# Router logits from the sums ahead of the normalisation, and the moves that go with it

## The chip, the cores and the metric

The kernel runs on one core of a Trainium2 chip. The metric is the device time of one execution in microseconds (us); the time of a kernel is the median of several runs. Beside the timed runs one execution was recorded by the hardware profiler; its trace gives the rows below.

## The reference

256 tokens of width 1024 go through two layers of a first block and one layer of a second, all in fp32. In short:

```python
# first block, layer 0 and layer 1
h = x @ w_in                       # layer 0: gated linear recurrence, layer 1: stick-breaking attention
mixed = concat(sequence_mix(h), memory_attention(h, mem @ w_mem_kv))
x = layer_norm(ALPHA * x + mixed @ w_o) * ln_mix_g + ln_mix_b
# mixture of experts: 4 groups of 4 experts, top 1 group, top 2 experts inside it
logits_g = x @ w_group + b_group             # 4 columns
logits_e = x @ w_router + b_router           # 16 columns
gates = softmax(logits_g)[group] * top2(softmax(logits_e[group]))
y = sum_e gates_e * (silu(x @ w_gate_e) * (x @ w_up_e)) @ w_down_e
x = layer_norm(ALPHA * x + y) * ln_ffn_g + ln_ffn_b
# second block
x = layer_norm_2(ALPHA_2 * x + forgetting_attention(x))
u, g = split(x @ ffn_w_up); x = layer_norm_2(ALPHA_2 * x + (gelu(conv3(g)) * u) @ ffn_w_down)
out = x + sigmoid(x @ ple_w_gate + ple_b_gate) * (p @ ple_w_proj)
```

`layer_norm` takes the mean from each row, divides by the root of variance plus 1e-5, multiplies by a gain and adds a bias. With s the sums ahead of the normalisation, m and r their mean and reciprocal deviation, g and b gain and bias, a logit is `r * (s @ (g * w) - m * sum(g * w)) + sum(b * w) + bias`: the logits can be had from s, given the products of the weights with g and b.

## The kernel before

The 256 tokens are two blocks of 128. All weights are read in 186 halves of 1 MB, in one fixed order, through a ring of four places (`raw`, `RING` = 4). SP issues a half's load as soon as VectorE has split the half four before it (`put`, L293). ScalarE rounds each half to the reduced type fp32r (`w_hi`, L1392), VectorE subtracts and keeps the rest (`w_lo`, L1826), and both may run up to three halves (`AHEAD`) in front of TensorE, which counts a used half by `half_used`. Activations are split in the same way (`xt_hi`, `xt_lo`; `mt_hi`, `mt_lo`), so a product is three passes (L599). Every engine's program is a list written out by hand; the order on an engine is the order of its lines, and semaphores join the engines.

**Opening.** SP loads the first half of the weights, then the second, then x in two column halves. TensorE transposes x (`turn`, L687, transposes at L695), ScalarE and VectorE split it, and `fm_half` makes the first products. ScalarE begins with six small loads, the router weights among them (`small_w`).

**Layer 0.** Halves A_F (3), A_Q (3), then `A_HALVES` from A_IG on: there the products of each half alternate with steps of the recurrence (`a_step`, L734). Each step's inputs come from VectorE and ScalarE (L1936 to L1967), and VectorE splits the halves between its parts of the steps (`split_to`, L1991 and L1995 ahead of the loop).

**Router.** `project` (L837) puts `mixed @ w_o` into PSUM, `norm` (L2062) makes sums, statistics, scale (L2087) and shift (L2092) for one block after the other, POOL gives the reciprocal deviation. `turn_block` (L699) transposes the normalised block, ScalarE and VectorE split it, and `logits_of` (L884) makes 16 passes whose result has experts as rows; ScalarE copies it, and `logits_back` (L895) turns it back to tokens as rows. `route` (L2157) on VectorE chooses the group (`first_of`, up to L2142), TensorE counts with it (`counted`), VectorE derives each token's place (L2178 to L2180, `load_max`, semaphore `placed`), makes the permutation `perm` (`place`, L2148) and weighs the experts (L2184 to L2208).

**Experts.** All engines read `load_max` (`value_load`) and branch on it (`If load > FAST_LIMIT`): if no group has more than 128 tokens, the tokens are gathered by group, two groups at a time (`gather`, L950: transposes of `perm` at L955, then 32 products with `mt_hi` and `mt_lo`, the split of the rounded x). `gates_of` picks the gates of the gathered rows. `group` (L1005 on TensorE) runs `gate_up`, `turn_h` (L1039) and `down` for four experts; VectorE's `hidden` (L2243) multiplies by the gate and its `spl` splits the next halves in between. `start_sums` (L904) puts x into the banks that take the experts' output.

**Attention and feed-forward of the second block.** SP loads p into `mixed` after `fox_taken` has reached 8 (L386), that is after VectorE's last rest of the attention's output, and only then the gains, the gate's bias and the first up-weights. TensorE makes the product PP of p inside the projection's end and leaves it in PSUM.

**End.** After the last norm `gate_tile` makes four tiles of 128 x 512; VectorE adds the bias (L2511), ScalarE takes the sigmoid, VectorE multiplies with PP in PSUM (L2518) and adds x (L2519), SP writes each tile.

## Time and profile before

| | |
|---|---|
| median of 3 timed runs | 1021.54 us (1020.36 to 1026.35) |
| the profiled execution | 1019.63 us |
| its span from first to last instruction | 1017.9 us |
| mean granted TensorE clock | 0.991 of full speed |
| busy: TensorE products | 974.3 us, 96% of the span |
| busy: TensorE weight loads, beside them | 844.7 us, 83% |
| busy: VectorE | 715.7 us, 70% |
| busy: ScalarE | 548.3 us, 54% |
| busy: GpSimd | 28.0 us, 3% |
| DMA | 205.86 MB, mean 202 GB/s |
| chain that ended last, by engine | TensorE 75%, VectorE 10%, ScalarE 5%, DMA 5%, issue 3% |

How to read it: an engine is busy while an instruction of it executes; shares are means over stages with different limits. "Issue" is time in which the engine waited for nothing that the trace shows, such as reading a value and branching. The chain is followed back from the last instruction, at each step to what released it. In a timeline row the bracket tells how long the engine was idle before the instruction and what released it.

### The profile page before, as it was taken

To read this page: it belongs to the slowest core of one execution; us is meant where nothing else is said; L and a number is where in the kernel's file an instruction comes from. 1 tells how busy PE (TensorE), PEld (TensorE's weight loads), DVE (VectorE), ACT (ScalarE), POOL (GpSimd) and SP (SyncE) were. 2 spreads that over 40 slices of the span, in tenths; PEclk is the share of its full clock that TensorE was granted. 3 is DMA by queue.
4 is the path that set the end of the run, shared out by engine and by line. 5 is a ranking of instruction groups with operands and counts; after the bars stand their busy time and mean duration, and the time that the engine had idled before them with its cause. 6 is when DMAs were issued, how large, how long until landed. Compare 5 with 4: busy or idle time off the path is not lost.

```text
span 1017.9 us, 15179 instructions
## 1 busy us (share of the span) xinstructions
PE 974.3 (96%) x5898; PEld 844.7 (83%) x5898; DVE 715.7 (70%) x865; ACT 548.3 (54%) x603; POOL 28.0 (3%) x65
## 2 busy tenths in 40 slices
PE   8989999899999999998899999999998999999987
PEld 7978988788788788877788888689976999998876
DVE  4688877788798874628689789845655766565574
ACT  4665644377677644554577677434552454454431
POOL 5000010000000000000000000000000000000000
PEclk9999999999999999999999999999999999999999
DMA  9643326199899944422399799646307755555611
GB/s 317 207 162 129 125 74 203 57 330 364 298 312 358 361 157 151 150 84 82 107 353 357 256 335 373 246 142 190 125 1 238 225 189 165 190 181 170 244 42 42
DMA packets 151700, 205.86 MB, mean 202 GB/s; under 512 B 6736, under 2 KB 122960, under 8 KB 151632
## 3 DMA queue, kind: packets, MB, share of 16 engines
q1 hardware_dynamic: 150768, 204.24, 59.7%
q8 instruction: 45, 0.74, 0.3%
q10 hardware_dynamic: 864, 0.70, 0.2%
q14 instruction: 23, 0.19, 0.1%
HBM read 203.86 MB, written 1.05 MB: 201 GB/s over the span
## 4 chain that ended last, share of the span: by engine, by line
PE 75%; DVE 10%; ACT 5%; DMA 5%; issue 3%; SPq 1%; POOL 0%; DVEq 0%; ACTq 0%
PE psum L599 73%; DVE w_lo L1826 4%; DMA raw<-in_w_up 3%; ACT w_hi L1392 2%; DVE xt_lo L1843 1%; ACT xt_hi L1392 1%; ACT arena L1392 1%; DMA x_res<-in_x 1%; DMA raw<-in_ffn_w_up 1%; DVE stats L2074 1%; PE psum L704 1%; DVE x_res L2092 1%; ACT mt_hi L1392 1%; PE psum L1039 1%; DVE x_res L2069 0%
## 5 line engine op out<-in xcount | busy, mean ns | idle before, releaser
L1826 DVE TENSOR_TENSOR w_lo<-raw,w_hi 128x2048 fp32r<-128x2048 f32 x184 | 418.2, 2287 | 72.5 <-ACT w_hi L1392 68.6
L1392 ACT ACTIVATE w_hi<-raw 128x2048 fp32r<-128x2048 f32 (+1 forms) x186 | 354.1, 1906 | 126.3 <-PE psum L599 56.9
L599 PE MATMUL psum<-xt_hi,w_hi 128*128 128x256 f32 x704 | 201.2, 286 | 2.1 <-DVEq L2472 1.4
L599 PE MATMUL psum<-xt_hi,w_lo 128*128 128x256 f32 x704 | 199.4, 283 | 0.0
L599 PE MATMUL psum<-xt_lo,w_hi 128*128 128x256 f32 x704 | 199.4, 283 | 0.0
L599 PE MATMUL psum<-w_hi,xt_hi 128*128 128x512 f32 (+1 forms) x432 | 170.7, 395 | 4.7 <-DVE xt_lo L1843 4.3
L599 PE MATMUL psum<-w_hi,xt_lo 128*128 128x512 f32 (+1 forms) x432 | 167.6, 388 | 0.0
L599 PE MATMUL psum<-w_lo,xt_hi 128*128 128x512 f32 (+1 forms) x432 | 167.2, 387 | 0.0
L599 PEld LDWEIGHTS psum<-xt_hi,w_hi 128*128 128x128 f32 x704 | 135.4, 192 | 3.3 <-issue 3.3
L599 PEld LDWEIGHTS psum<-xt_hi,w_lo 128*128 128x128 f32 x704 | 135.5, 192 | 0.0
L599 PEld LDWEIGHTS psum<-xt_lo,w_hi 128*128 128x128 f32 x704 | 135.3, 192 | 0.0
L599 PEld LDWEIGHTS psum<-w_hi,xt_hi 128*128 128x128 f32 x432 | 81.6, 189 | 21.8 <-DVE xt_lo L1843 3.7
L599 PEld LDWEIGHTS psum<-w_hi,xt_lo 128*128 128x128 f32 x432 | 81.5, 189 | 16.9
L599 PEld LDWEIGHTS psum<-w_lo,xt_hi 128*128 128x128 f32 x432 | 81.6, 189 | 15.3
L1392 ACT ACTIVATE arena<-arena 128x512 f32<-128x512 f32 (+2 forms) x62 | 40.8, 660 | 69.5 <-DVE arena L1947 21.6
L1392 ACT ACTIVATE xt_hi<-psum 128x512 fp32r<-128x512 f32 (+1 forms) x52 | 34.9, 694 | 78.6 <-PE psum L704 47.5
L599 PE MATMUL psum<-w_hi,mt_hi 128*128 128x512 f32 (+1 forms) x192 | 73.6, 383 | 1.5 <-DVE arena L2468 1.5
L599 PE MATMUL psum<-w_hi,mt_lo 128*128 128x512 f32 (+1 forms) x192 | 71.7, 373 | 0.0
L599 PE MATMUL psum<-w_lo,mt_hi 128*128 128x512 f32 (+1 forms) x192 | 71.6, 373 | 0.0
L1392 ACT ACTIVATE arena<-psum 128x256 f32<-128x256 f32 (+3 forms) x79 | 42.9, 553 | 46.2 <-PE psum L599 25.7
L1843 DVE TENSOR_TENSOR xt_lo<-psum,xt_hi 128x512 fp32r<-128x512 f32 (+1 forms) x52 | 40.9, 810 | 29.9 <-ACT xt_hi L1392 29.9
L599 PE MATMUL psum<-w_hi,ht_hi 128*128 128x512 f32 x128 | 52.3, 409 | 0.3 <-issue 0.2
(246 smaller groups left out, 1200.9 us busy)
## 6 DMA issues: line engine op xcount, KB each, us to landing
raw<-in_w_gate SPq DMA_DIRECT2D x64, 512.0 KB, 5.2
raw<-in_w_up SPq DMA_DIRECT2D x64, 512.0 KB, 6.5
raw<-in_w_down SPq DMA_DIRECT2D x64, 512.0 KB, 5.6
raw<-in_ffn_w_up SPq DMA_DIRECT2D x44, 512.0 KB, 4.6
raw<-in_a_w_in SPq DMA_DIRECT2D x26, 512.0 KB, 6.4
raw<-in_attn_w_in SPq DMA_DIRECT2D x24, 512.0 KB, 5.9
raw<-in_ffn_w_down SPq DMA_DIRECT2D x22, 512.0 KB, 4.4
raw<-in_w_o SPq DMA_DIRECT2D x16, 512.0 KB, 4.5
```

Source lines behind the costliest of these rows:

```text
L599: return pe.matmul(o, l, r, start=start, stop=stop, skip_group_check=skip)
L704: last = pe.transpose(turned(b)[:, k // 4, k % 4, :], x_res[:, b, P * k:P * k + P], ident[:])
L1039: last = pe.transpose(psum[:, h_bank(j, dense), P * nb * f + P * b:P * nb * f + P * b + P], ex_h[:, j % 2, b, P * f:P * f + P], ident[:])
L1392: return act.activation(o, i, f, **kw)
L1826: return dve.tensor_tensor(w_half(h, w_lo), w_half(h, raw), w_half(h, w_hi).bitcast(F32), ALU.subtract).then_inc(lo_split, 1)
L1843: return dve.tensor_tensor(o, whole, hi.bitcast(F32), ALU.subtract)
L2074: own.did(dve.bn_stats(stats[:, b, c, :], src))
L2092: dve.scalar_tensor_tensor(x, x, rstd[:, b:b + 1], gain[:, 1, :], ALU.mult, ALU.add)\
```

## The change

- *Opening.* SP's order becomes x0, first weight half-piece, x1, second piece; ScalarE's small loads (one more, `ln_fm`: gain and bias with features as rows) follow its first splits; the first products go by column halves of x.
- *Folded weights.* VectorE multiplies the router weights by the norm's gain (`r_w`) and by its bias (`r_beta`) and sums both over a partition's features; TensorE sums over partitions by one product with `ones`; VectorE keeps `r_less` and `r_more`. TensorE waits for them (`r_sums_out`) ahead of `A_HALVES`.
- *Logits.* `turn_raw` transposes the raw sums, inside the projection and, for the second block, in the middle of MK1 (layer 0) or behind the projection (layer 1); ScalarE copies them (`raw_out`); `raw_logits` makes eight native fp32 products per block with tokens as rows; VectorE's `mix_norm` applies mean and deviation. `logits_of` and `logits_back` are left for the attention's forget gate alone.
- *Entry into the experts.* `perm` is made ahead of `placed`; the rest of x is taken per block after it; the first gather, in four pieces, goes ahead of the branch, `start_sums` behind it; the experts' weights are made behind the gather's rests; VectorE splits to the sixth half of the group (`spl(6)`) and copies the slot gates itself ahead of the first hidden tile; `gates_of` goes into the second `gate_up`.
- *Norms.* `shift` works in two halves of 512 columns, each signalled; `turn_block` waits for each.
- *Second block.* p is loaded behind layer 1's experts into a place of its own; SP waits for the forget gate's logits ahead of the gate's bias and no longer for `fox_taken`; ScalarE copies PP out of PSUM (`pp_out`).
- *End.* Block 0 is split ahead of block 1's statistics; filler products (`keep_busy`) stand around the first transposes; five tiles, the last two of 256 columns; PP is read from SBUF.

The diff, cut to its core:

```diff
             def gains(g, b, n):
 
                 if n:
-                    sp.wait_ge(ln_done, 2 * n)
+                    sp.wait_ge(ln_done, 4 * n)
                 for i, v in enumerate((g, b)):
                     sp.dma_start(gain[:, i, :], v.rearrange("(o d) -> o d", o=1).to_broadcast([P, D]))\
                         .then_inc(gain_in, 16)
 
             wa = a["a_w_in"][0]
             first = fm(wa, SEQ_W)(raw[:, 0, :])
-            sp.dma_start(*first[0]).then_inc(sem("first_in"), 16)
-            sp.dma_start(*first[1]).then_inc(raw_in[0], 16)
-            sp.nop().then_inc(raw_in[0], 16)
-            h = 1
             for c in range(2):
                 cs = slice(512 * c, 512 * c + 512)
                 sp.dma_start(x_res[:, :, cs], a["x"][0].rearrange("(b p) d -> p b d", p=P)[:, :, cs])\
                     .then_inc(sem(f"x_in{c}"), 16)
+                sp.dma_start(*first[c]).then_inc(raw_in[0] if c else sem("first_in"), 16)
+            sp.nop().then_inc(raw_in[0], 16)
+            h = 1
...
-            sp.wait_ge(sem("fox_taken"), 8)
-            sp.dma_start(mixed[:, :, 0:256], a["p_2"][0, 0].rearrange("(b p) d -> p b d", p=P)).then_inc(p_in, 16)
             gains(a["ln_mix_g_2"][0], a["ln_mix_b_2"][0], 4)
+            sp.wait_ge(sem("logits"), 1)
...
             def turn_block(s, n, b):
 
                 pe.wait_ge(tr_lo, s)
-                pe.wait_ge(ln_done, 2 * n + b + 1)
                 for k in range(KC):
+                    if k % 4 == 0:
+                        pe.wait_ge(ln_done, 4 * n + 2 * b + k // 4 + 1)
...
+                if j == 1:
+                    pe.wait_ge(tr_lo, 4)
+                    pe.wait_ge(sem("r_sums_in"), 1)
+                    mm(psum[:, 5, 0:80], ones[:], r_sums[:].rearrange("p n l e -> p (n l e)"), True, True)\
+                        .then_inc(sem("r_summed"), 1)
+            pe.wait_ge(sem("r_sums_out"), 1)
...
+                        if b and half == 0:
+                            turn_raw(0, 0)
...
+            def turn_raw(layer, b):
+
+                for c in range(2):
+                    pe.wait_ge(sem("sum_ready"), 4 * layer + 2 * b + c + 1)
+                    for k in range(4 * c, 4 * c + 4):
+                        last = pe.transpose(turned(b)[:, c, k % 4, :], x_res[:, b, P * k:P * k + P], ident[:])
+                    last.then_inc(sem("raw_turned"), 1)
+
+            def raw_logits(layer, b):
+
+                for k in range(KC):
+                    if k % 4 == 0:
+                        pe.wait_ge(sem("raw_out"), 4 * layer + 2 * b + k // 4 + 1)
+                    last = mm(psum[:, 4 + b, 0:20], xt_raw[:, k, P * b:P * b + P], r_w[:, layer, k, :],
+                              k == 0, k == KC - 1)
+                last.then_inc(sem("raw_logits"), 1)
...
-                t = SETS[f"L{2 * layer}"]
-                w = r_w[:, layer, :, :, :]
-                turn_block(t, 2 * layer, 0)
+                raw_logits(layer, 0)
                 if layer == 0:
-                    fm_half("MK1", mt_hi, mt_lo)
+                    def turn_within(share):
+                        if share == 0.5:
+                            turn_raw(0, 1)
+
+                    fm_half("MK1", mt_hi, mt_lo, None, turn_within)
                 else:
-                    keep_busy(14, 4)
-                logits_of(w, 20, t, 0, 6)
-                turn_block(t, 2 * layer, 1)
-                keep_busy(6, 5)
-                logits_of(w, 20, t, 1, 6)
-                keep_busy(3, 5)
-                logits_back(20, r_both, 6)
-                keep_busy(4, 5)
+                    turn_raw(1, 1)
+                    keep_busy(3, 0)
+                raw_logits(layer, 1)
+                keep_busy(8, 0)
...
-                pe.wait_ge(sem("x_rest"), layer + 1)
-                start_sums(0)
-                start_sums(1)
+                mm(psum[:, 6, 0:4], before[:], og[:, 0:4], True, True)
+                mm(psum[:, 6, 4:8], ones[:], og[:, 0:4], True, False)
+                mm(psum[:, 6, 4:8], before[:], og[:, 4:8], False, True)
+                mm(psum[:, 6, 8:12], ones[:], og[:, 0:4], True, False)
+                mm(psum[:, 6, 8:12], ones[:], og[:, 4:8], False, True).then_inc(sem("counted"), 1)
+                keep_busy(8, 0)
                 pe.wait_ge(sem("placed"), layer + 1)
                 load = pe.value_load(load_max[0:1, 0:1], min_val=0, max_val=T)
...
+                    pe.wait_ge(sem("x_rest"), 2 * layer + 2)
+                    for r in range(4):
+                        if r == 2:
                             pe.wait_ge(s["perm_out"], i + 1)
-                        for k in range(4 * r, 4 * r + 4):
+                        for k in range(2 * r, 2 * r + 2):
...
+                            if j == 1 and half == 0 and q == 0 and not dense:
+                                gates_of(i)
...
+                gather(0)
+                start_sums(0)
+                start_sums(1)
                 with pe.If(load > FAST_LIMIT):
-                    gather(0)
...
+            pe.wait_ge(sem("pp_out"), 1)
+            keep_busy(3, 4)
             turn_block(SETS["L5"], 5, 0)
-            gate_tile(0, 0)
+            keep_busy(4, 4)
+            gate_tile(0)
             turn_block(SETS["L5"], 5, 1)
-            gate_tile(0, 1)
-            for j in range(2):
-                gate_tile(1, j)
+            for n in range(1, len(GATE_TILES)):
+                gate_tile(n)
...
+                def raw_out(b):
+                    for c in range(2):
+                        act.wait_ge(sem("raw_turned"), 4 * layer + 2 * b + c + 1)
+                        fn(xt_raw[:, 4 * c:4 * c + 4, P * b:P * b + P], turned(b)[:, c, :, :], ACT.Copy)\
+                            .then_inc(sem("raw_out"), 1)
+
+                def round_x(b):
+                    act.wait_ge(ln_done, 8 * layer + 2 * b + 2)
+                    act.wait_ge(half_used, base)
+                    fn(x_hi[:, b, :], x_res[:, b, :], ACT.Copy).then_inc(sem("x_rounded"), 1)
+
+                raw_out(0)
+                round_to(base + 2)
                 if layer == 0:
-                    copy_unit("MK1", mem_k[:, 1, :, :].rearrange("p c t -> p (c t)"), 4)
-                split_block(SETS[f"L{2 * layer}"], 1)
-                round_x()
-                act.wait_ge(sem("logits_t"), layer + 1)
-                fn(logits_t[0:40, :], psum[0:40, 6, 0:T], ACT.Copy).then_inc(sem("logits_copied"), 1)
+                    raw_out(1)
+                    copy_unit("MK1", mem_k[:, 1, :, :].rearrange("p c t -> p (c t)"), 7)
+                    round_x(0)
+                else:
+                    round_x(0)
+                    raw_out(1)
                 round_to(base + 3)
-                act.wait_ge(sem("group_log"), layer + 1)
-                fn(rt[:, 40:48], rt[:, 40:48], ACT.Exp).then_inc(sem("group_exp"), 1)
-                act.wait_ge(sem("expert_log"), layer + 1)
-                fn(rt[:, 104:112], rt[:, 104:112], ACT.Exp).then_inc(sem("expert_exp"), 1)
+                round_x(1)
...
+            act.wait_ge(half_used, AT["PP"] + 1)
+            for b in range(TB):
+                last = fn(pp[b], psum[:, 4 + 2 * b:6 + 2 * b, :].rearrange("p c n -> p (c n)"), ACT.Copy)
+            last.then_inc(sem("pp_out"), 1)
...
+                    dve.wait_ge(small_in, 96)
+                    whole_w = small_w[:, 0:2, :].rearrange("p l (k e) -> p l k e", k=KC)
+                    for o, part in ((r_w[:], 0), (r_beta, 1)):
+                        scale = ln_fm[:, :, part, :].rearrange("p l (k o) -> p l k o", o=1).to_broadcast([P, 2, KC, 20])
+                        own.did(dve.tensor_tensor(o, whole_w, scale, ALU.mult))
+                    own.settle()
+                    for n, v in enumerate((r_w[:], r_beta)):
+                        own.did(dve.tensor_reduce(r_sums[:, n, :, :], v.rearrange("p l k e -> p l e k"), AX, ALU.add))
+                    own.settle()
+                    dve.nop().then_inc(sem("r_sums_in"), 1)
...
             split_to(AT["A_Q"] + 3 + AHEAD)
+            dve.wait_ge(sem("r_summed"), 1)
+            summed_w = psum[:, 5, 0:80].rearrange("p (n l e) -> p n l e", n=2, l=2)
+            own.did(dve.tensor_scalar(r_less[:], summed_w[:, 0, :, :], -1.0, None, ALU.mult))
+            own.link(dve.tensor_tensor(r_more[:], summed_w[:, 1, :, :], r_bias[:], ALU.add))
+            dve.nop().then_inc(sem("r_sums_out"), 1)
...
+                        if b and n == 5:
+                            split_block(then, 0)
...
+                def unscaled(b):
+                    dve.wait_ge(sem("raw_logits"), 2 * layer + b + 1)
+                    own.did(dve.scalar_tensor_tensor(r_log[:, b, :], r_less[:, layer, :], mv[:, b, 0:1],
+                                                     psum[:, 4 + b, 0:20], ALU.mult, ALU.add))
+
+                def scaled(b):
+                    dve.wait_ge(rstd_ready, 3 + 2 * n + b + 1)
+                    own.did(dve.scalar_tensor_tensor(r_log[:, b, :], r_log[:, b, :], rstd[:, b:b + 1],
+                                                     r_more[:, layer, :], ALU.mult, ALU.add))
+
+                ready(0)
+                sums(0)
+                scale(0)
+                own.settle()
+                shift(0)
+                ready(1)
+                sums(1)
+                scale(1)
+                unscaled(0)
+                unscaled(1)
+                own.settle(1)
+                scaled(0)
+                own.settle(1)
+                scaled(1)
+                own.settle()
+                choose_group(layer)
+                shift(1)
+                place_slots(layer)
+                for b in range(TB):
+                    dve.wait_ge(sem("x_rounded"), 2 * layer + b + 1)
+                    rest(x_lo[:, b, :], x_res[:, b, :], x_hi[:, b, :]).then_inc(sem("x_rest"), 1)
+
+            def choose_group(layer):
...
+            def place_slots(layer):
+
                 dve.wait_ge(sem("counted"), layer + 1)
-                own.link(dve.tensor_copy(r_pos.rearrange("p n g -> p (n g)"), psum[:, 5, 0:12]))
+                own.link(dve.tensor_copy(r_pos.rearrange("p n g -> p (n g)"), psum[:, 6, 0:12]))
+                place(layer, None)
                 own.link(dve.tensor_reduce(r_mx, r_pos[:, 2, :], AX, ALU.max))
                 own.link(dve.tensor_copy(load_max[:], r_mx))
                 dve.nop().then_inc(sem("placed"), 1)
-                place(layer, None)
+
+            def weigh_experts(layer):
...
+                    if q == 0 and not dense:
+                        spl(6)
+                        slot_gates()
...
+                weigh_experts(layer)
+                load = dve.value_load(load_max[0:1, 0:1], min_val=0, max_val=T)
...
+            dve.wait_ge(sem("pp_out"), 1)
+            for n in range(len(GATE_TILES)):
                 gate_sum(n)
                 gate_out(n)
```

## Rows read from the trace of the kernel before

**Rows 1.** Windows: length, busy of PE, PEld, DVE, ACT, POOL, PEclk, DMA share, GB/s

```profile
52.30:148.00 95.70, 92.22 (x641) 83.79 (x642) 79.10 (x175) 53.70 (x76) 2.99 (x3) 1.00 0.34 114
52.30:58.10 5.80, 5.70 (x24) 4.43 (x24) 4.91 (x4) 5.77 (x6) 0.00 (x0) 1.00 0.73 210
200.00:275.00 75.00, 74.66 (x348) 61.31 (x348) 64.56 (x49) 55.18 (x48) 0.00 (x0) 1.00 0.95 323
988.00:995.40 7.40, 7.40 (x26) 5.90 (x27) 7.36 (x5) 0.20 (x1) 0.00 (x0) 0.77 0.00 0
```

**Rows 2.** Timeline, opening: start, length, instruction, [idle before <- releaser]

```profile
12.29 1.97 PE L695 MATMUL psum<-ident,x_res 128*128 128x128 f32 x8 [1.22 <-DMA x_res<-in_x]
```

**Rows 3.** Timeline around the first half of A_IG, VectorE, then TensorE

```profile
37.54 2.29 DVE L1826 TENSOR_TENSOR w_lo<-raw,w_hi 128x2048 fp32r<-128x2048 f32 x1 [0.43 <-ACT w_hi L1392]
...
53.63 4.58 DVE L1826 TENSOR_TENSOR w_lo<-raw,w_hi 128x2048 fp32r<-128x2048 f32 x2 [0.89 <-ACT w_hi L1392]
...
52.35 0.47 PE L599 MATMUL psum<-w_hi,xt_hi 128*128 128x512 f32 x1 [0.20 <-DVE w_lo L1826]
```

**Rows 4.** Timeline, placed slots and transposed permutation, layer 0, then layer 1

```profile
190.15 0.16 DVE L2180 CAST load_max<-rt 128x1 int32<-128x1 f32 x1
190.46 1.11 DVE L2153 TENSOR_SCALAR perm<-slot_no,rt 128x128 fp32r<-128x128 f32 x4
...
194.64 0.66 PE L955 MATMUL psum<-ident,perm 128*128 128x128 f32 x4 [1.41 <-issue]
...
485.09 0.15 DVE L2180 CAST load_max<-rt 128x1 int32<-128x1 f32 x1
...
489.58 0.73 PE L955 MATMUL psum<-ident,perm 128*128 128x128 f32 x4 [2.95 <-issue]
```

**Rows 5.** Timeline, entry into layer 0's experts: VectorE, TensorE's first turned tile

```profile
191.49 0.18 DVE L2184 TENSOR_TENSOR rt<-rt 128x32 f32<-128x32 f32 x1
...
195.30 0.20 DVE L2208 TENSOR_TENSOR rt<-rt 128x32 f32<-128x32 f32 x1
...
200.22 1.22 DVE L1843 TENSOR_TENSOR xt_lo<-psum,xt_hi 128x1024 fp32r<-128x1024 f32 x1 [0.69 <-ACT xt_hi L1392]
201.36 6.72 DVE L1826 TENSOR_TENSOR w_lo<-raw,w_hi 128x2048 fp32r<-128x2048 f32 x3
...
211.57 0.38 PE L1039 MATMUL psum<-ident,arena 128*128 128x128 f32 x2
```

**Rows 6.** Chain of waits (start, length, what): half a gather, layer 0, layer 1

```profile
195.30 1.93 PE psum L599 x16
...
490.31 3.36 PE psum L599 x16
```

**Rows 7.** Timeline, router and first turned tile of layer 1

```profile
469.61 1.28 DVE L2069 SCALAR_TENSOR_TENSOR x_res<-x_res,psum 128x512 f32<-128x512 f32 x2
...
483.10 0.17 DVE L2142 SCALAR_TENSOR_TENSOR rt<-rt 128x8 f32<-128x8 f32 x1
...
508.02 0.38 PE L1039 MATMUL psum<-ident,arena 128*128 128x128 f32 x2
```

**Rows 8.** SP's longest wait (us, times, longest); timeline into the feed-forward

```profile
SPq L387 <- DVE mt_lo L1843: 35.6, 1, 35.6
...
780.44 1.91 ACT L1392 ACTIVATE w_hi<-raw 128x2048 fp32r<-128x2048 f32 x1 [10.92 <-DMA raw<-in_ffn_w_up]
...
783.61 1.97 PE L704 MATMUL psum<-ident,x_res 128*128 128x128 f32 x8 [4.69 <-DVE mt_lo L1843]
...
795.39 0.38 PE L599 MATMUL psum<-xt_hi,w_hi 128*128 128x256 f32 x1 [1.40 <-DVEq L2472]
```

**Rows 9.** Timeline, the gate tiles

```profile
988.00 0.50 PE L599 MATMUL psum<-w_hi,xt_hi 128*128 128x512 f32 x1 [2.29 <-DVE xt_lo L1843]
...
990.98 4.49 DVE L1826 TENSOR_TENSOR w_lo<-raw,w_hi 128x2048 fp32r<-128x2048 f32 x2
...
1012.62 0.69 DVE L2511 TENSOR_TENSOR arena<-psum,arena 128x512 f32<-128x512 f32 x1 [2.63 <-PE psum L599]
```

295 lines of the change are left out of this document (156 added, 139 removed).

## The prediction

> **What bounds the kernel now.** I read the windows by stage first, then the timeline of each stretch that the change touches, the chain of waits last. The windows say that TensorE is the bound wherever products run: 92.22 us busy of 95.70 from the first layer's projection to the end of its recurrence, 74.66 of 75.00 in the experts, where DMA has a share of 0.95 besides [rows 1]. In such stretches a delay put in ahead cannot be made up: from 52.3 to 148.0 there are 3.48 us of TensorE idle time in all. So the change is priced at the stretches where TensorE waits: the opening, the two entries into the experts, the step from the attention's output to the feed-forward, and the end. The sum is made on the profiled execution (1019.63 us; its span is 1017.9). It lies 1.91 below the median of 1021.54 and 0.73 below the fastest of the three timed runs, so I leave it unadjusted.
>
> **A. Opening and layer 0's projection: +7.6.** The input now comes ahead of the weights. TensorE's second set of transposes waited 1.22 us for it [rows 2], so at most about 1.2 is won; I take 1.0, because the first weights then come later and ScalarE has seven small DMA issues between its first splits. VectorE gets two products and two sums for the folded router weights, about 2.3 us with gaps, estimated from the split's 2.29 us for 2048 elements a row [rows 3], for four of 320 elements. They stand ahead of the split at 37.54 [rows 3]. From there splits follow each other without slack (TensorE waited 0.20 us on the one that ends at 52.2), so the chain arrives about 0.9 later than now.
>
> The costly line is TensorE's new wait for r_sums_out, placed ahead of the first product of the A_IG halves. VectorE signals it only after `split_to` of the two next halves: that is the pair which begins at 53.63 and lasts 4.58 us [rows 3]. It ends at 58.2; with 0.9 of lateness and 0.5 for the two little operations the signal comes at 59.6. TensorE now begins at 52.35 [rows 3]. It would begin at 59.7: +7.3. Everything on TensorE's queue is behind that wait: A_IG's 24 products, then all steps of the recurrence. After seven idle us the engine starts at a lower clock: at the end of the kernel, after idle time, 24 such products and two neighbours took 7.40 us at a mean of 0.77 of 2.4 GHz, against 5.70 at 1.00 here [rows 1]; +1.7. Some is given back: VectorE keeps working on the recurrence while TensorE is held, so that TensorE's waits between its step products shrink; of the 3.48 I take 1.4. Together +7.6. Bounds: 7.3 less the lateness, at the full clock, with all 3.48 given back, is +2.9; nothing but the clock's 1.7 and 0.5 more lateness is +9.5.
>
> **B. Entry to layer 0's experts: +4.8.** The logits now come from the raw sums: eight transposes, a copy, eight products per block, no split and no way back. In layer 0 the turned second block waits inside the memory-key product, so the slots are placed at about 190.0, against 190.3 [rows 4]: the product hides the gain. The move behind it matters more. Before, between the placed slots and the first transposes of perm lay 4.33 us (190.31 to 194.64), in layer 1 4.34 (485.24 to 489.58) [rows 4], though perm itself was done 1.27 after the former: TensorE was reading the load and branching. Now the gather stands ahead of the branch, with the read still ahead of both; I take 3.0 for the read alone, since VectorE goes through its branch with no gap at all (200.22 plus 1.22 is 201.44, its next split starts at 201.36 [rows 5]).
>
> From placed to the first turned hidden tile then: read 3.0; transposes 0.7; gather 5.6 (16 products took 1.93 in layer 0 and 3.36 in layer 1 after 2.95 us of waiting [rows 6]: 3.9 to 6.7 for 32, and now TensorE comes from waiting in both layers); rounding 0.7 and rest 0.8 of the last piece (half of 1.22 [rows 5] and its passing). Now the weights of the experts, which stood before the gather's rests (191.49 to 195.50, 4.0 us [rows 5], hidden behind TensorE's read and transposes), come after them on VectorE, uncovered: 4.0. Behind them VectorE's own value read and branch: 2.0, between nothing (hidden as now) and the 4.2 that TensorE needs. Then four weight splits of 2.29 [rows 3], which now go out in one go ahead of the first hidden tile: 9.15. Copy of the slot gates 0.3, hidden 0.5. Sum 26.8, so 216.8 where it was 211.57 [rows 5]: +5.2. Pair 1 gathers in four pieces and starts a little earlier: -0.4. TensorE meets this as a wait at gate_up(1) and another at turn_h(0); ScalarE's next rounding and SP's next load hang on the same halves, and with DMA at 0.95 and TensorE at 99.5% nothing catches up [rows 1]. Net +4.8. Bounds: VectorE's read free and the gather at full clock, +1.1; the read at 4.2 and the gather at 6.7, +8.1.
>
> **C. Entry to layer 1's experts: -1.4.** Here nothing hid the old way. The second block's sums start at 469.61 [rows 7]; they, the statistics and the scaling take 4.2 us on VectorE, TensorE's transposes, copies and native products about 4 beside it, then the logits and the group choice 2 to 3: 477.1 against 483.3 [rows 7]. The counting (2.0) and perm (1.1), which moves ahead of the signal, make 480.2 against 485.24. With the same 26.8 behind it the first turned tile is at 507.0 against 508.02 [rows 7]: -1.0, and -0.4 in pair 1. Bounds as in B: -5.1 to +1.9.
>
> **D. From attention to the feed-forward: -5.0.** SP now loads p early and no longer holds the first up-weights behind the attention's last rest: it stood 35.6 us there [rows 8]. The chain goes on from that: ScalarE waited 10.92 us for this load, its split ended at 782.4, only then the rounding of p, VectorE's rest of it, and TensorE's transposes, after 4.69 us of idle [rows 8]. With the loads early the transposes need only the norm, about 779.8: -3.8. The 1.40 us wait ahead of the feed-forward [rows 8] goes with the loads too; I take 1.2. In its place the new copies of the p product (two of about 1 us on ScalarE) lie ahead of work that is not yet due. Bounds -3.5 and -6. What is late next is the second block's norm.
>
> **E. The end: -2.9.** Splitting block 0 ahead of measuring block 1, the first gate tile starts 1.3 earlier than 988.00, where it waited 2.29 [rows 9], and at the full clock, since filler products stand in front (5.7 instead of 7.40 [rows 1]). That is 3 us, but tile 1 then waits for the last splits, which end at 995.5 now [rows 9] and move by 1.5; so 1.9 remains at the last product. The last tile is half as wide: the sum at 1012.62 of 0.69, gate, product and sum behind it [rows 9] become 1.0 shorter. Bounds -2 and -3.7. The halved shifts of the other norms I cost at nothing: the same VectorE time in two parts, hidden behind TensorE's filler products.
>
> **Sum:** 7.6 + 4.8 - 1.4 - 5.0 - 2.9 = +3.1, from 1019.63 to 1022.7; I say 1023. A measurement of this kernel can tell about 1% from no change, 10.2 us: below 1011 it is faster, above 1032 slower.
>
> The read and the branch together are 4.3 us here, and no row parts them. The Trainium skill (Advanced Engine Details and Errata, Control Flow Timing) gives a compare-and-branch about 0.1 us; by it almost all of the 4.3 is the value read, which stays ahead of the gather. My sum by it would be 1.2 longer in each layer, and that makes a rival below.
>
> **The rivals.**
> - *The read is the whole of the 4.3 us, the branch nothing.* For it: VectorE's branch leaves no gap [rows 5]. Against it: perm's last part and the semaphores lie in the 4.3 as well. Each layer +1.2: 1025.1. The page named above would have it so. Chance 0.12.
> - *The held start is hidden.* TensorE's 3.48 us of waits are all taken back and the clock stays up: A +2.9 instead of +7.6, 1018.0. For it: VectorE and ScalarE get seven us ahead. Against: TensorE has hardly a wait to give after 62.7. 0.10.
> - *Faster: the entries are cheap too.* VectorE's read runs beside the gather, the gather runs at full clock, and A is held for its least: 2.9 + 1.1 - 5.1 - 6 - 3.7 = -10.8, 1008.8. For it: VectorE's read was invisible before. Against: it then had TensorE's read beside it, now it has splits behind it. 0.16.
> - *Slower: VectorE becomes the bound at the start of the experts.* If its read costs 4.2 as TensorE's does (+2.2 a layer), hidden(0) falls behind in both pairs, as the four splits in a row do in pair 1 too (one split of 2.29 more than now, and the gate copy 0.4): 2 x 2.2 + 2 x 2.7 = +9.8, 1032.5. It decides once the four splits and the gate copy end after gate_up(1)'s last product. 0.15.
> - *The logits do not come earlier* in layer 1, because scaling must wait for the raw transposes and those for the projection: C loses 5.0, 1027.7. 0.05.
> - The forecast: 0.42.
>
> **How the numbers follow.** The likeliest case gives 1023. The range takes in the forecast with its bounds, the three rivals next to it, and half of the outer two, which leaves 0.16 outside: 1010 to 1033. The faster case lies below 1011 (0.16), the slower one above 1032 (0.15); the rest, 0.69, is within 1%.
>
> **What would show it.** A: TensorE's first A_IG product near 59.7, its idle time released by VectorE's r_more; if it starts near 53 the term is gone. B: the perm transposes 3 us after load_max, VectorE's weighing after the last gather rest, four splits in a row ahead of the first hidden tile, turn_h(0) near 224 (216.8 and A's 7.6). C: group choice 6 us earlier against the projection's end. D: no long wait of SP and no 10.9 us wait of ScalarE. E: the first gate tile at 5.7 us. The prediction is wrong if the experts' stretches, which I hold fixed, get longer or shorter by themselves.

## The result

The changed kernel takes 1017.25 us (median of 14 runs, 1015.91 to 1019.34) against 1022.56 before (14 runs, 1019.23 to 1026.35): a ratio of 0.9948, 95% interval 0.9934 to 0.9962. That is half a per cent faster where I had forecast 0.3% slower: the time lies inside my range and within the 1% that had the largest chance, but the sign is wrong. The profiled execution after took 1017.32 us, 2.31 less than the one before, where the medians are 5.31 apart: the trace which I worked from was a quick execution, 2.93 below its own median. A second trace of the kernel before (below) took 1024.12.

From the page after (busy time, share of the span, instructions):

```profile
PE 973.5 (96%) x5918; PEld 846.2 (83%) x5918; DVE 716.6 (71%) x895; ACT 549.8 (54%) x608; POOL 28.1 (3%) x65
```

The totals have hardly moved, so the page can't tell where the time went. Places do. The table takes the lag of the changed kernel behind the two traces of before at the ends of my five terms, and the difference from one end to the next:

| term, up to | predicted | against the first trace | against the second |
|---|---|---|---|
| A, transposes ahead of the first projection (147.97; 147.43; after 153.76) | +7.6 | +5.8 | +6.3 |
| B, transposes of the normalised sums behind layer 0's experts (356.18; 358.45; 365.80) | +4.8 | +3.8 | +1.0 |
| C, the same behind layer 1's experts (653.89; 656.63; 658.95) | -1.4 | -4.6 | -5.0 |
| D, first product of the feed-forward (795.39; 799.86; 795.83) | -5.0 | -4.6 | -6.4 |
| E, end of the span (1017.9; 1022.4; 1015.6) | -2.9 | -2.7 | -2.8 |
| sum | +3.1 | -2.3 | -6.8 |

One trace of the changed kernel stands behind this table. The runs below that leave a stretch alone give its term again: A +5.8 to +8.3 (four traces), B -1.5 to +3.8 and C -2.7 to -5.9 (six traces each), D and E as in the table within 0.2. So A came as priced, D and E too by their sums, while B came out some 3.7 lower than I said and C some 3.1 (means of the six traces against the mean of the two of before: +1.1 and -4.5).

**A in the trace.** Timeline of the changed kernel, VectorE's weight splits and router sums, then TensorE:

```profile
53.05 4.58 DVE L1871 TENSOR_TENSOR w_lo<-raw,w_hi 128x2048 fp32r<-128x2048 f32 x2 [0.88 <-ACT w_hi L1429]
57.54 0.19 DVE L2052 TENSOR_SCALAR r_less<-psum 128x40 f32<-128x40 f32 x1
57.65 0.19 DVE L2053 TENSOR_TENSOR r_more<-psum,r_bias 128x40 f32<-128x40 f32 x1
...
29.91 1.91 PE L704 MATMUL psum<-ident,mixed 128*128 128x128 f32 x16
...
39.41 0.36 PE L606 MATMUL psum<-xt_hi,w_hi 128*128 128x256 f32 x1 [1.85 <-DVE w_lo L1871]
...
57.95 0.80 PE L606 MATMUL psum<-w_hi,xt_hi 128*128 128x512 f32 x1 [6.37 <-DVEq L2054]
```

Windows of the held stretch and of the 24 products behind it (columns as in [rows 1]):

```profile
52.30:57.95 5.65, 0.00 (x0) 0.00 (x0) 4.79 (x4) 5.33 (x6) 0.00 (x0) 0.79 0.80 247
57.95:65.60 7.65, 7.65 (x24) 6.11 (x25) 2.77 (x8) 1.26 (x2) 0.00 (x0) 0.71 0.66 232
```

The wait is where the prediction had it, and its releaser is the line behind r_more (DVEq L2054): against [rows 3], the first A_IG product moved from 52.35 to 57.95, and the 24 products took 7.65 us at a granted 0.71 instead of 5.70. The signal came at 57.8, not 59.6: the chain of splits came 0.6 earlier than before, not 0.9 later. That goes with the early arrival of x in this trace: TensorE first transposed it at 8.65, against 10.0 before. In the traces of runs 2 and 4, with the same opening and the same signal, x came at 9.91 and 9.99; there the pair of splits begins at 54.27 and 54.33, TensorE at 59.18 and 59.24 (at a granted 0.62 and 0.61 over the next 7.7 us), and the term ends at 155.69 and 155.75, which is 7.7 to 8.3 behind.

**B and C in the trace.** Timeline, layer 0 and then layer 1: the placed slots, TensorE's transposes of perm, its first gather product, its first expert product, VectorE's first split behind its branch, TensorE's first turned tile:

```profile
195.29 0.15 DVE L2296 CAST load_max<-rt 128x1 int32<-128x1 f32 x1
196.40 0.65 PE L980 MATMUL psum<-ident,perm 128*128 128x128 f32 x4 [0.63 <-issue]
198.00 0.39 PE L606 MATMUL psum<-perm,mt_hi 128*128 128x256 f32 x1 [0.95 <-DVE mt_lo L1888]
207.79 0.47 PE L606 MATMUL psum<-w_hi,xt_hi 128*128 128x512 f32 x1 [2.36 <-issue]
210.57 6.70 DVE L1871 TENSOR_TENSOR w_lo<-raw,w_hi 128x2048 fp32r<-128x2048 f32 x3 [1.70 <-issue]
221.37 0.38 PE L1065 MATMUL psum<-ident,arena 128*128 128x128 f32 x2
...
489.69 0.15 DVE L2296 CAST load_max<-rt 128x1 int32<-128x1 f32 x1
490.62 0.65 PE L980 MATMUL psum<-ident,perm 128*128 128x128 f32 x4 [0.44 <-issue]
492.40 0.39 PE L606 MATMUL psum<-perm,mt_hi 128*128 128x256 f32 x1 [1.13 <-DVE mt_lo L1888]
501.01 0.47 PE L606 MATMUL psum<-w_hi,xt_hi 128*128 128x512 f32 x1 [2.68 <-issue]
503.17 2.29 DVE L1871 TENSOR_TENSOR w_lo<-raw,w_hi 128x2048 fp32r<-128x2048 f32 x1 [1.40 <-issue]
512.95 0.38 PE L1065 MATMUL psum<-ident,arena 128*128 128x128 f32 x2
```

Against [rows 4] this parts what was one piece of 4.3 us: the transposes now come 0.96 and 0.78 after load_max is written (195.44 to 196.40, 489.84 to 490.62), and the branch, which now stands behind the gather, leaves TensorE idle for 2.36 and 2.68. I had taken 3.0 for the read and at most 1.3 for the branch.

The trace of the kernel before had it already. Its views of the tile load_max and of the branch's line list TensorE's reading of the value and its branch as records of their own, which the timeline leaves out. PEldq is TensorE's sequencer; the numbers are both layers' durations (ns, least/median/most) and their starts (us). The kernel before, then the changed kernel:

```profile
L948 PEldq TENSOR_LOAD <-load_max x2: 311/398/485, 190.4 to 485.3; - x2
L1085 PEldq COMPARE_BRANCH  x2: 3322/3411/3500, 191.3 to 486.0; - x2
...
L973 PEldq TENSOR_LOAD <-load_max x2: 320/406/491, 195.5 to 489.9; - x2
L1112 PEldq COMPARE_BRANCH  x2: 5473/5580/5687, 202.1 to 495.1; - x2
```

Before, the read took 0.31 to 0.49 us and the branch 3.32 and 3.50. In the changed kernel the branch takes 5.47 and 5.69, but it begins while TensorE is still busy with the gather and the starting sums, whose last product ends 3.3 and 3.2 us later; what is left of it is the idle time. The Trainium skill's 0.1 us for a compare-and-branch (Advanced Engine Details and Errata, Control Flow Timing) is not what these traces show of TensorE's branch.

Then TensorE, not VectorE, ends last. Windows of the changed kernel: the gather of layer 0, and the 36 products behind the branch in layer 0 and in layer 1:

```profile
198.00:203.40 5.40, 5.39 (x32) 5.40 (x33) 3.55 (x4) 1.79 (x3) 0.00 (x0) 0.68 0.32 87
207.70:217.70 10.00, 9.91 (x37) 8.01 (x38) 7.94 (x11) 5.56 (x4) 0.00 (x0) 0.83 0.36 125
501.00:509.30 8.30, 8.29 (x38) 6.87 (x38) 6.80 (x8) 5.17 (x4) 0.00 (x0) 1.00 0.36 113
```

TensorE is busy throughout from the branch to the turned tile, over these products in layer 0 at 0.83 of its clock, in layer 1 at 1.00. From placed to the first turned tile it is 25.9 and 23.1 us, where I had 26.8 for both. In the five other traces that leave the entry alone it is 24.3 to 24.7 in layer 0 and 23.1 to 24.7 in layer 1.

**D and E in the trace.** Timeline of the changed kernel: ScalarE's split of the first up-weights, TensorE's transposes of the second norm, the first product of the feed-forward, then the first gate tile, the second, and the last sum:

```profile
777.47 1.92 ACT L1429 ACTIVATE w_hi<-raw 128x2048 fp32r<-128x2048 f32 x1 [2.21 <-PE psum L606]
785.45 1.09 PE L714 MATMUL psum<-ident,x_res 128*128 128x128 f32 x8 [0.82 <-DVE mt_lo L1888]
795.83 0.38 PE L606 MATMUL psum<-xt_hi,w_hi 128*128 128x256 f32 x1 [1.55 <-DVEq L2597]
...
986.99 0.50 PE L606 MATMUL psum<-w_hi,xt_hi 128*128 128x512 f32 x1
994.63 0.47 PE L606 MATMUL psum<-w_hi,xt_hi 128*128 128x512 f32 x1 [1.02 <-DVE w_lo L1871]
...
1011.58 0.42 DVE L2634 TENSOR_TENSOR arena<-psum,arena 128x256 f32<-128x256 f32 x1 [1.08 <-PE psum L606]
```

ScalarE's 10.92 us wait of [rows 8] is gone, TensorE's idle fell from 4.69 to 0.82. But the 1.40 us wait ahead of the feed-forward, which the prediction let go with the loads, is still there: 1.55. What was won behind the transposes is the clock. Windows from the transposes to the feed-forward's first product, before and after:

```profile
783.61:795.39 11.78, 10.38 (x47) 8.62 (x47) 11.13 (x14) 6.16 (x7) 0.55 (x1) 0.86 0.52 165
785.45:795.83 10.38, 8.83 (x46) 7.21 (x47) 10.28 (x15) 6.21 (x7) 0.54 (x1) 1.00 0.03 7
```

In the gate tiles the first no longer waits 2.29 [rows 9], the second waits 1.02 for the splits, as the prediction named.

### The profile page after: what moved, and what is told of

Its sections match the earlier page's. It is cut to its first block, busy times and chain, and to the rows that moved or that the text cites. A ratio compares the mean times of both kernels' runs of the same rounds, so it can differ in the third digit from the quotient of the medians.

```text
span 1015.6 us, 15265 instructions
## 1 busy us (share of the span) xinstructions
PE 973.5 (96%) x5918; PEld 846.2 (83%) x5918; DVE 716.6 (71%) x895; ACT 549.8 (54%) x608; POOL 28.1 (3%) x65
## 4 chain that ended last, share of the span: by engine, by line
PE 73%; DVE 11%; DMA 5%; ACT 5%; issue 4%; POOL 0%; SPq 0%; ACTq 0%; POOLq 0%; DVEq 0%
PE psum L606 71%; DVE w_lo L1871 5%; ACT w_hi L1429 3%; DMA raw<-in_w_down 2%; DMA raw<-in_w_up 2%; ACT arena L1429 1%; DMA raw<-in_attn_w_in 1%; DVE stats L2133 1%; DVE xt_lo L1888 1%; DVE mt_lo L1888 1%; DVE x_res L2153 1%; ACT xt_hi L1429 0%; PE psum L1065 0%; PE psum L1314 0%; ACT L1429 0%
## 5 line engine op out<-in xcount | busy, mean ns | idle before, releaser
L606 PE MATMUL psum<-w_hi,xt_hi 128*128 128x512 f32 (+1 forms) x440 | 173.8, 395 | 15.7 <-DVEq L2054 6.4
L606 PE MATMUL psum<-w_lo,xt_hi 128*128 128x512 f32 (+1 forms) x440 | 169.4, 385 | 0.0
L606 PEld LDWEIGHTS psum<-w_hi,xt_lo 128*128 128x128 f32 x440 | 83.6, 190 | 17.1
L606 PEld LDWEIGHTS psum<-w_lo,xt_hi 128*128 128x128 f32 x440 | 83.9, 191 | 15.1
L1429 ACT ACTIVATE arena<-arena 128x512 f32<-128x512 f32 (+3 forms) x63 | 41.0, 652 | 78.8 <-DVE arena L2001 28.1
L1429 ACT ACTIVATE arena<-psum 128x256 f32<-128x256 f32 (+2 forms) x85 | 46.5, 562 | 63.3 <-PE psum L606 32.4
L1429 ACT ACTIVATE xt_hi<-psum 128x512 fp32r<-128x512 f32 (+1 forms) x52 | 32.0, 629 | 62.0 <-PE psum L714 31.6
L606 PE MATMUL psum<-w_hi,ht_lo 128*128 128x512 f32 x128 | 50.2, 393 | 0.0
```

Source lines behind the costliest of these rows:

```text
L606: return pe.matmul(o, l, r, start=start, stop=stop, skip_group_check=skip)
L1429: return act.activation(o, i, f, **kw)
```

## The experiments

Each is the changed kernel with one edit, unless told otherwise; times are medians against the changed kernel's 1017.25, ratios against the kernel before on the same chip.

**1. The router sums signalled early.** The rival here was that the held start costs little.

```diff
             split_to(AT["A_Q"] + 1 + AHEAD)
+            dve.wait_ge(sem("r_summed"), 1)
+            ... r_less, r_more ...
+            dve.nop().then_inc(sem("r_sums_out"), 1)
             dve.wait_ge(sem("g_ready"), 3)
             dve.wait_ge(consts, 2)
             a_logs(0)
             split_to(AT["A_Q"] + 3 + AHEAD)
-            dve.wait_ge(sem("r_summed"), 1)
-            ... r_less, r_more ...
-            dve.nop().then_inc(sem("r_sums_out"), 1)
```

> The changed kernel with one edit: VectorE makes r_less and r_more, and signals them, as soon as the half ahead is split (about 51.6 in the trace of the changed kernel), not behind the split pair that ends at 57.6. Theory (the wait is a plain delay, 6.4 us of idle TensorE and 2.1 of lower clock, of which 1.9 was given back): the first A_IG product starts near 52.1, the 24 products take 5.7 instead of 7.8, the seventh step's products start near 62.6 as before, and the end comes about 6 us earlier, near 1011. Rival (the wait is absorbed, since VectorE's steps ran ahead during it): the waits between step products come back and the gain is 2 us or less, 1015 or more.

1010.66 us (1010.27 to 1013.12), ratio 0.9872 (0.9822 to 0.9922): 6.6 off. Timeline of TensorE in this run:

```profile
52.21 0.50 PE L606 MATMUL psum<-w_hi,xt_hi 128*128 128x512 f32 x1 [0.38 <-DVEq L2050]
...
59.28 1.16 PE L606 MATMUL psum<-arena 128*128 128x128 f32 x8 [1.34 <-DVE arena L2021]
...
62.30 0.94 PE L606 MATMUL psum<-arena 128*128 128x128 f32 x6 [0.52 <-DVE arena L2021]
```

The waits between the step products are back (1.34, 0.52), and still 6.2 us are won at the step at 62.30 (68.53 in the changed kernel). The held start is the largest cost that these runs found in the change, and it is a matter of where two lines stand.

**2. p loaded late again.**

```diff
-            sp.dma_start(p_in_t, ...).then_inc(p_in, 16)      # behind layer 1's experts
...
             put(rows(a["ple_w_proj_2"][0], 0))
+            sp.wait_ge(sem("fox_taken"), 8)
+            sp.dma_start(p_in_t, ...).then_inc(p_in, 16)
```

> The changed kernel with the load of p put back: SP waits for the attention's last rest (fox_taken 8) and then loads p, the gains and the bias, ahead of the up-weights, as before the change. Theory (the step from attention to feed-forward gained by the early loads alone): ScalarE's wait of about 10.9 us for the first up-weights and TensorE's idle 4.7 come back, and the end is 5.3 us later, near 1022.6. Rival (the gain is that of the halved shift, the norm's new waits and PP's copy): under 1.5 us is lost.

1021.13 us (1018.86 to 1024.26): 3.9 lost. SP's long wait is back in its list of waits (total, times, longest):

```profile
SPq L395 <- DVE mt_lo L1889: 35.6, 1, 35.6
```

So is ScalarE's for the up-weights in its timeline, and the feed-forward starts at 799.29 instead of 795.83:

```profile
784.28 1.91 ACT L1430 ACTIVATE w_hi<-raw 128x2048 fp32r<-128x2048 f32 x1 [9.93 <-DMA raw<-in_ffn_w_up]
```

From the end of term C to that product it is 4.4 us longer than in the changed kernel, and the clock of 0.86 between transposes and feed-forward is back. So the early loads carry most of D (4.4 of 4.6 to 6.4); by the medians the theory's 5.3 was 1.4 too much. The halved norm and PP's copy were not tried by themselves.

**3. The gather and the starting sums behind the branch.** In the kernel before, the gather stood there too, but the starting sums ahead of the read.

```diff
-                gather(0)
-                start_sums(0)
-                start_sums(1)
                 with pe.If(load > FAST_LIMIT):
+                    gather(0)
+                    start_sums(0)
+                    start_sums(1)
...
                     for i in range(PAIRS):
-                        if i:
-                            gather(i)
+                        gather(i)
+                        if i == 0:
+                            start_sums(0)
+                            start_sums(1)
```

> The changed kernel with TensorE's first gather and the starting sums put back behind the branch, in both layers. Theory (TensorE's own chain ends last at the entry: reading the value takes 0.8 to 1.0, the branch 2.4 to 2.7, and the branch now leaves TensorE cold ahead of the first expert products): the transposes come 3.3 instead of 1 after the placed slots, the gather starts about 1 later, TensorE saves the idle 2.4 and the low clock behind it; the first turned tile moves by -2.5 to +1 in each layer, the end 1012.5 to 1019. Rival, the prediction's own (VectorE ends last there): the last rest of the gather, the weighing and the four splits all move by 1 to 1.5, and so does the first turned tile in each layer: 1019.5 to 1020.5.

1023.78 us (1021.39 to 1026.0): 6.5 lost, more than either theory said. Timeline of layer 0 in this run:

```profile
195.52 0.15 DVE L2298 CAST load_max<-rt 128x1 int32<-128x1 f32 x1
201.38 1.11 PE L980 MATMUL psum<-ident,perm 128*128 128x128 f32 x4 [5.38 <-issue]
214.98 8.90 DVE L1873 TENSOR_TENSOR w_lo<-raw,w_hi 128x2048 fp32r<-128x2048 f32 x4 [1.71 <-issue]
217.33 0.50 PE L606 MATMUL psum<-w_hi,xt_hi 128*128 128x512 f32 x1 [2.07 <-DVE w_lo L1873]
224.53 0.44 PE L1065 MATMUL psum<-ident,arena 128*128 128x128 f32 x2 [0.51 <-DVE arena L2375]
```

Read and branch together now take 5.7 us (195.67 to 201.38; 4.5 in layer 1), and with the gather that late VectorE does end last: TensorE waits 2.07 for the third half and 0.51 for the hidden tile. My sum for B and C, with VectorE last, is nearer to this kernel (28.9 and 27.3 for my 26.8) than to the changed one. From placed to the first turned tile it is 2.9 and 4.2 us longer than in the changed kernel, so putting the gather and the sums ahead of the branch is worth some 7 us in the two layers: the gain that I had missed.

**4. Starting sums of block 0 ahead of the gather.**

```diff
-            def start_sums(c):
+            def start_sums(b):
...
+                    if i == 0:
+                        pe.wait_ge(sem("x_rest"), 2 * layer + 1)
+                        start_sums(0)                        # block 0, four products
                     pe.wait_ge(sem("x_rest"), 2 * layer + 2)
...
                 gather(0)
-                start_sums(0)
                 start_sums(1)
```

> The changed kernel with the starting sums of block 0 (four products) moved from behind the gather into the time in which TensorE waits for the rest of block 1 (0.95 and 1.13 us idle). Theory (TensorE's chain ends last): the gather starts within 0.2 us of where it did, start_sums behind it takes 1.0 instead of 2.0, and the first turned tile is 1.0 earlier in each layer, and 1.5 more in layer 0 if the gather then runs at the full clock: the end 2 to 3.5 earlier, 1013.8 to 1015.3. Rival (VectorE ends last): the first turned tile doesn't move, 1017.3.

1014.23 us (1012.81 to 1017.52): 3.0 off, in the middle of the theory. TensorE's chain did end last in the changed kernel. Now VectorE stands close behind; timeline of TensorE in layer 0:

```profile
206.10 0.47 PE L606 MATMUL psum<-w_hi,xt_hi 128*128 128x512 f32 x1 [1.11 <-DVE xt_lo L1890]
...
213.40 0.50 PE L606 MATMUL psum<-w_hi,xt_hi 128*128 128x512 f32 x1 [1.62 <-DVE w_lo L1873]
...
220.60 0.44 PE L1068 MATMUL psum<-ident,arena 128*128 128x128 f32 x2 [0.49 <-DVE arena L2375]
```

The last two waits are for VectorE, the third half and the hidden tile. The first is the branch once more, though its bracket names a rest of VectorE: that rest ended at 205.4, the branch (from 202.2, 3.69 long) at 205.9. From placed to the turned tile layer 0 fell from 25.9 to 23.2, layer 1 only from 23.1 to 22.9, less than the 1.0 of the theory. The trace is the slowest of the seven runs, 1017.52: its slots in layer 0 were placed 2.0 later than in the changed kernel's trace, with x at 9.99.

**5. The kernel before once more.**

> The kernel before, unchanged, for a second trace. The profiled execution on which the prediction's sum was made took 1019.63 us, 2.9 below the median of 22 runs (1022.56). Theory (the first trace was a quick execution in one or two places): stage by stage this one agrees within 0.5 us but for the opening and the experts, where loads land at other times, and its time is 1020 to 1025. Rival: it agrees with the first in every stage within 0.5 us, 1019 to 1020.

1024.12 us, one execution. Three rows of it that answer to [rows 4, 8]:

```profile
195.36 1.12 PE L955 MATMUL psum<-ident,perm 128*128 128x128 f32 x4 [1.75 <-issue]
...
784.11 1.91 ACT L1392 ACTIVATE w_hi<-raw 128x2048 fp32r<-128x2048 f32 x1 [11.84 <-DMA raw<-in_ffn_w_up]
...
787.29 1.12 PE L704 MATMUL psum<-ident,x_res 128*128 128x128 f32 x4 [5.61 <-DVE mt_lo L1843]
```

The two traces part at two places above all: layer 0's entry (the first turned tile from -0.5 to +2.1 against the first trace) and the step to the feed-forward (+2.7 to +4.5). Both are places where TensorE comes back from a wait at a lower clock. At the second the change takes the wait out (4.69 and 5.61 before, 0.82 after); at the first it does not (1.96 and 2.30 in all from placed to the turned tile before, 3.94 after). The rival is out, and the theory had not named the step to the feed-forward.

**6. The opening, in three runs:** SP's old order; ScalarE's small loads first; the first products in the old order of their columns.

```diff
+            sp.dma_start(*first[0]).then_inc(sem("first_in"), 16)      # weights_first
+            sp.dma_start(*first[1]).then_inc(raw_in[0], 16)
             for c in range(2):
                 ... x ...
-                sp.dma_start(*first[c])...
```

```diff
+            act.dma_start(small_w[:, 0:2, :], a["r_weights"])...       # small_loads_first
+            ... six more ...
             act.preload_act_table_set("natural_log_exp_and_others")
```

```diff
-                if s is not None:                                      # columns_order
-                    order.sort(key=lambda v: v[1] // 4)
```

> The changed kernel with SP's old order in the opening: both pieces of the first weight half ahead of x. Theory (x first gave 2.7 us at the transposes of the memory, where the prediction took 1.0): those transposes begin at 31.4 to 32.6 instead of 29.9, and the end comes 1.5 to 2.7 later, 1018.8 to 1020. Rival, the prediction's term: 1.0 later or less, 1018.3.

> The changed kernel with ScalarE's seven small loads put back ahead of its first splits. With SP's old order the transposes of the memory began at 30.15 instead of 29.91, so x first is not what gained 2.7 us there. Theory (the small loads delayed x: before, x was transposed at 10.0, in the changed kernel at 8.7): x arrives 1 us later again, the first products begin 1 later, the memory is turned at 31 to 32 and the end comes 1 to 2 us later. Rival (the products in the order of x's halves gain it: the first 48 run through from 12.15 without the second half of x): ScalarE's second weight half is even earlier (12.6 instead of 14.0), the memory is turned at 28.5 to 29.9, the end is the same or 1 us earlier, 1016 to 1017.3.

> The changed kernel with the first products in their old order: all eight input tiles for the first 128 columns, then for the second. Of the 2.7 us that the opening gained ahead of the memory's transposes (29.9 against 32.6), the small loads gave 1.5 and x first nothing. Theory (the order by halves of x gives the rest): TensorE waits inside the first half for the second half of x, as it did for 0.41 at 16.72 before, the memory is turned 1 to 1.5 later, near 31, and the end comes 0.5 to 1.5 later, 1017.8 to 1018.8. Rival: no difference, 1017.3; the rest is the spread of the opening itself (x was transposed between 8.4 and 10.1 in the traces so far).

1017.81, 1018.73 and 1018.08 us: 0.6, 1.5 and 0.8 later, in a spread of 2 us and more within each, and by the ratios (0.9958, 0.9954, 0.9949 against the changed kernel's 0.9948) not to be told from it. The memory's transposes began at 30.15, 31.43 and 31.10, but in the nine traces whose opening and folding are the changed kernel's they begin anywhere from 29.62 to 31.19. Counted from the first transposes of x it is steadier: 21.2 us in all nine and with SP's old order, 21.7 with the small loads in front and in the order by columns (there TensorE waits 0.66 for the second half of x), 22.6 and 21.9 in the two traces before. So SP's order, which I had priced, gives nothing, and the other two about 0.5 each behind x (one trace each). x itself was first transposed between 8.43 and 9.99 in those nine, at 10.0 and 10.1 before; the 9.76 with the small loads in front lies within that, so that they hold x back is not shown. Of the 2.7 us between the two first traces (32.62 to 29.91), 1.35 is when x came.

**7. Putting edits together.** First the early signal and the starting sums (run twice); then VectorE's entry in another order on top (run twice); then the folding of the router weights taken apart, with the new order and without it.

```diff
                 first_of(r_o1, r_i4, r_m[:, 4, :])
 
+            def weigh_rest(layer):                         # weigh_split: the rest of weigh_experts
+
...
                     if q == 0 and not dense:
-                        spl(6)
+                        if i == 0:
+                            spl(3)
+                            weigh_rest(layer)
+                        spl(5)
                         slot_gates()
```

```diff
+                if j == 1:                                 # fold_late, fold_and_between
+                    fold(r_w[:], 0)
+                if j == 2:
+                    fold(r_beta, 1)
...
-                if j == 1:                                 # TensorE: product with ones
+                if j == 2:
...
-            pe.wait_ge(sem("r_sums_out"), 1)
...
             def a_step(st):
+                if st == 1:
+                    pe.wait_ge(sem("r_sums_out"), 1)
```

> The changed kernel with both edits that gained: the router sums signalled early, and the starting sums of block 0 ahead of the gather. Theory (they lie in different stretches and add up): 6.6 and 3.0 us off the changed kernel's 1017.3, 1007.7. Rival (what the early signal saves at the start is partly eaten at layer 0's entry, which the load of weights bounds): 1009.5 or more.

> As the run with both edits, and VectorE's work at the entry in another order: only the first five operations of the weighing ahead of its branch, then the third weight half, then the rest of the weighing, then two halves more (not three) ahead of the slot gates and the first hidden tile. Theory (once the starting sums are out of TensorE's way, VectorE ends last at the entry: TensorE waited 1.6 and 0.9 for the third half and 0.5 for the first hidden tile): the second gate_up starts without a wait, the first turned tile comes 2.1 earlier in layer 0 and 1.2 in layer 1, 3.3 in all, near 1004.5. Rival (TensorE or the loads still end last): 1 us or less.

> The run early_and_between once more, on the same chip as fold_late and in more rounds, since the two entry orders differed by less than their spread (1008.8 and 1009.4): 1007.5 to 1009.5.

> The run weigh_split once more beside the run above. Theory (VectorE ends last at layer 1's entry, 1.7 us in the trace, and nothing is gained in layer 0, where the products run at the lower clock behind the branch): 1.5 us under early_and_between. Rival: no difference beyond 0.5 us.

> The run weigh_split with the folding of the router weights taken apart: the product and sum with the gain behind VectorE's second forget half, those with the bias behind the third, so that the fifth weight half is split first; TensorE's product with ones behind A_Q2 and its wait only ahead of the second step, which takes that bank. Theory (the fold stands in the chain of splits that TensorE waits on, 1.85 us at A_Q1, and the gaps of 1.4 us behind each forget half can hide it): A_Q1 begins 1.9 earlier and the first A_IG product at 50.0 to 50.6 instead of 51.9, the end 1.5 to 2 us earlier than weigh_split, 1007. Rival (ScalarE's chain sets the next halves): under 0.7 us.

> The changed kernel with the three edits that gained (early signal, starting sums of block 0 ahead of the gather, folding in two parts behind the forget halves) and VectorE's entry in the changed kernel's order. Theory (the entry's other order gained nothing or lost 1 to 2 us in the medians: 1009.4 and 1010.6 against 1008.8 and 1008.7): fold_late's 1007.8 less 0.5 to 1.5, near 1006.5. Rival: 1007.8 or more, the orders are alike.

| run | median us (lowest to highest) | ratio to before |
|---|---|---|
| early_and_between | 1008.78 (1007.99 to 1010.15) | 0.9880 (0.9862 to 0.9897) |
| again | 1008.74 (1008.06 to 1010.13) | 0.9859 (0.9834 to 0.9885) |
| weigh_split | 1009.36 (1006.65 to 1012.03) | 0.9897 (0.9876 to 0.9918) |
| again | 1010.64 (1007.80 to 1011.67) | 0.9871 (0.9847 to 0.9896) |
| fold_late | 1007.80 (1005.55 to 1009.96) | 0.9845 (0.9820 to 0.9870) |
| fold_and_between | 1006.07 (1005.62 to 1007.84) | 0.9841 (0.9813 to 0.9868) |

Of the 9.6 us that the two edits gained singly, 8.5 came together. The other order at the entry is a miss: in the traces layer 1's first turned tile came 1.7 earlier after its slots both times, layer 0's 0.1 and then 2.1, and yet the medians are 0.6 and 1.9 above the plain order's. Both traces are the quickest of their runs (1006.65 and 1007.80), so they don't show what makes the others longer. Folding late gains about 2.7 (1006.07 against 1008.76, the mean of the two, on other chips; on one and the same chip fold_late is 2.8 under weigh_split): TensorE's 1.85 us wait at A_Q1 is gone from its trace, where this is the only wait of TensorE between 36 and 52:

```profile
44.62 0.36 PE L606 MATMUL psum<-xt_hi,w_hi 128*128 128x256 f32 x1 [0.23 <-DVE w_lo L1874]
```

fold_and_between has the lowest median, 1.6% under the kernel before and about 1.1% under the changed kernel.

## Why the prediction was wrong

- **The step that failed, for B and C: "I take 3.0 for the read alone", with "no row parts them".** The read takes 0.3 to 0.5 us, with what goes with it 0.8 to 1.0 until the transposes come; the branch takes 3.3 to 3.5 in the kernel before and 5.5 to 5.7 in the changed one, where 2.4 to 2.7 of it are left idle. The trace that I priced from holds both records. My argument, that VectorE passes its branch with no gap [rows 5], is right of VectorE and does not hold for TensorE. So what the change moves behind the gather and the starting sums is the large part; with it in front, 4.5 and 3.7 long and uncovered, the entries are 2.9 and 4.2 us longer (run 3).
- **What followed from it.** I had VectorE end last. TensorE did; VectorE does if the gather is held (run 3) or TensorE is relieved (run 4), and by 0.3 us in layer 0 of two runs (1 and the order by columns). The changed kernel shows VectorE's own read and branch at 1.7 and 1.4, near my 2.0. The sum also lacked the 0.95 and 1.13 for which TensorE waits for the rest of x, and in layer 1 the gather, which I had at 5.6, ran in 4.1, at the full clock. Together B came out some 3.7 lower and C some 3.1. The logits themselves were priced well: slots placed at 479.6 on the old clock (489.84 less the lag of 10.2 ahead of layer 1), predicted 480.2.
- **A, right.** The wait stood where I put it, and the clock behind it cost 1.95 (7.65 against 5.70) where I had 1.7. The changed kernel's trace falls 1.3 to 1.8 short of +7.6, with an x that came 1.3 early; with x as late as before the term is +7.7 to +8.3 (runs 2 and 4). The 1.0 that I credited to SP's order is not shown (run 6).
- **D and E, right in the sum:** -4.6 to -6.4 for -5.0, -2.7 for -2.9. In D the transposes came 3.2 earlier for 3.8 (against the first trace). The other 1.2 came by luck: the wait that I let go stayed, and the clock gave 1.4 instead. The second gate tile waits for the splits, as named.
- **The basis.** I left the sum on an execution that was 0.7 below the fastest of its three runs. It was quick at layer 0's entry and at the step to the feed-forward; against it the changed kernel's trace is 2.3 faster, against the second 6.8, and the medians say 5.3.
- **The rivals.** Both that cost a longer read are out: the branch is not free. The held start was not hidden (run 1). VectorE did not become the bound, though run 3 shows that it was near: held by 4.8 and 3.7 us at the transposes, the turned tile moved by 2.9 and 4.2. What happened lies between the forecast and the faster case, nearest to its "the entries are cheap too", without its hidden start.

## What to carry to other kernels

Where a timeline shows one gap for two things, here reading a value and branching on it, don't split it by the behaviour of another engine: ask the trace for the value's tile and the branch's line, which may hold a record of each, and if it doesn't, price the change once for each end. A signal is best sent at the first place where its inputs stand, when a whole queue waits for it: here that was worth 6.6 us, more than the change's whole net gain of 5.3. And take two traces of the kernel before where its runs spread, since a term read from one trace carries that spread: here term A differs by 2 us between traces with the same opening and the same signal.
